# One burst of matmuls for the four heads of a state-space group, behind the chunk's last unit

## The chip, the cores and the metric

The kernel runs on one core of one Trainium2 chip. The metric is device time in microseconds for one execution of the whole program, the median of several runs.

## The reference, cut to what matters

The program computes two blocks of a network on 256 tokens of width 2048 in float32: a first block with a state-space scan (SSD) and a gated mixing branch, and a second block with window attention, a gated recurrence and stick-breaking attention. The change touches the part of the first block in which the scan's output is made. There are 32 heads of 64 columns in 8 groups of four; B and C are shared by a group. Cut down to that part:

```python
CB = einsum('bcqgn,bckgn->bcgqk', Cc, Bc)                  # one matrix per group
Lmat = exp(where(mask, acs_q - acs_k, -inf))               # one per head
y_diag = einsum('bcgqk,bcgrqk,bckgrp->bcqgrp', CB, Lmat, x * dt)
y_off = einsum('bcqgn,bcgrpn,bcqgr->bcqgrp', Cc, h_starts, exp(acs))
y = y_diag + y_off                  # forward, and the same backward in time; both are summed
```

The kernel folds forward and backward direction into one 256 x 256 matrix per head: exponentials of row sums, masked by direction, summed, times CB. A matmul with the head's 64 columns of x then gives y_diag.

## The kernel before, in words

**Chunks and units.** The whole program is a row of chunks (table `PHASES`, L97), each a 512-column block of a weight matrix. A chunk is cut into eight units of 512 KB of weights. A unit goes through four engines: SyncE loads it into `raw` (four slots), ScalarE rounds it to `w_hi` (`hi`, L1238), VectorE makes the rest `w_lo` = raw - `w_hi` (`lo`, L1891), and TensorE multiplies with both (`unit`, L608: 12 matmuls of 512 columns into `acc`). `w_hi` and `w_lo` have four slots as well. So `hi` of a unit waits until TensorE has finished the unit four before it (semaphore `unit_used`), `lo` waits for `hi` (`hi_ready`), the load of the unit four later waits for `lo`, and TensorE waits for `lo` (`lo_ready`).

**What sets the order.** Every engine has its own queue, and the order in it is written out by hand. On TensorE, `chunk` (L690) runs units 0 to 7 and calls a hook behind a unit where a dictionary has one. On ScalarE and VectorE, `split_steps` (L474) runs `hi` or `lo` of the chunk's units 3 to 7 (steps 3 to 7), then of the next chunk's units 0 to 2 (steps 8 to 10), and behind each step the work that the dictionary `mid` has for it; last comes the eviction of the chunk's accumulators. So ScalarE and VectorE are about three units ahead of TensorE. The DMA queues: SyncE issues the weights, ScalarE's queue the row loads below.

**The state-space stage.** Eight chunks in a row carry one group g each beside their weights: U's last two, M's four (a loop of two passes) and S's first two. A group's steps, with c the chunk and x = 0, 1 the pair of heads:

- TensorE, behind unit 0: `ssd_cb` (L881), CB in six matmuls and the state products in six. Behind units 4 and 7 (`Y_HOOK`, L141): `ssd_y(g, x)` (L903), the burst of 16 small matmuls of pair x, which waits for `m_ok`, the pair's finished matrix. Every matmul of a burst appears as two records.
- ScalarE: `rows_load(g, x)` (L1442), two DMAs of 256 KB that copy rows of sums into `ex_a` (x = 0) or `ex_b` (x = 1), after the burst that read that buffer last (`y_done`); `cb_out` (L1436), CB out of PSUM; `exps(g, r)` (L1458), four exponentials for head r, after GpSimd's mask (`masked`); `states_hi` (L1468) for the next group; `gate_out` (L1483), the M and S chunks' eviction.
- GpSimd: per group `mask(g, 0)` and `mask(g, 1)` (L2825), four instructions each, after the rows have landed; then `group(g + 1)` (L2808), the next group's copies of B and C and a product for y.
- VectorE: `y_sum(g - 1)` (L2220), `off_out` (L2191), `states_lo` (L2204) and `heads(g, x)` (L2209): two sums and one product with CB over the pair, after the pair's exponentials (`e_ok`); it raises `m_ok`. The chunk's eviction is `u_out` or `gated`.

TensorE's queue is in order: while `ssd_y` waits, all weight matmuls behind it wait. The same holds for VectorE behind `heads` and for ScalarE behind a wait.

Of the kernel before, what the change touches and what calls it, by code (L numbers as in the profile page):

```python
# [24 lines left out]
RH = HEADS // GROUPS  # L25
# [114 lines left out]
X1_DONE = [1 + max(n for n, (_, p) in enumerate(X1_ORDER) if p == q) for q in range(4)]  # L140
Y_HOOK = (4, 7)  # L141
GATE_BEAT = [-9, -8, -7, -5, -2] + [19 + (19 * n) // 13 for n in range(27)]
# [65 lines left out]
def two_blocks_kernel(nc, ins, out):  # L208
# [168 lines left out]
    with ctx:  # L377
# [225 lines left out]
        def _(pe):  # L603
# [157 lines left out]
            for kind, r, u in PREFIX:  # L761
# [9 lines left out]
                else:  # L771
                    pe.wait_ge(h_ok, u // 2 * 2 + 2)
                    kks = (1,) if u == 0 else range(2)
                    mid = {0: lambda: ada_turn(UPC - 1)} if u == 12 else {}
# [127 lines left out]

            def ssd_y(g, x):  # L903

                pe.wait_ge(m_ok, g * 2 + x + 1)
                if g and x == 0:
                    pe.wait_ge(y_ok, g)
                for r in (2 * x, 2 * x + 1):
                    for t in range(NT):
                        for k in range(NT):  # L910
                            for c in (0, 64):
                                q0 = 384 * k + t * P + c
                                o = nc.tensor.matmul(SB[2][c:c + 64, t * 256 + r * HD:t * 256 + (r + 1) * HD],  # L913
                                                     EX[x][:, r % 2, q0:q0 + 64],
                                                     XH[:, k, bass.ds(g * 256 + r * HD, HD)], start=k == 0, stop=k == NT - 1,
                                                     tile_position=(0, c))
                o.then_inc(y_done, 1)

            def ssd_hooks(g):
                return {0: lambda: ssd_cb(g), Y_HOOK[0]: lambda: ssd_y(g, 0), Y_HOOK[1]: lambda: ssd_y(g, 1)}  # L920

# [313 lines left out]
        def _(act):  # L1235
# [118 lines left out]
            H = lambda f, *a: (lambda: f(*a))  # L1354
# [87 lines left out]
            def rows_load(g, x):  # L1442

                if isinstance(g, int) and g == 0:
                    if x == 0:
                        act.wait_ge(stored, 16)
                        act.wait_ge(sg_ok, 8)
                else:
                    act.wait_ge(y_done, g * 2 + (x - 1))
                h0 = g * 4 + 2 * x  # L1450
# [25 lines left out]
            def ssd_mid(g):  # L1476
                mid = {3: lambda: (rows_load(g, 1), cb_out(g)), 4: H(exps, g, 0), 5: H(exps, g, 1), 7: H(exps, g, 2), 8: H(exps, g, 3)}
                if not isinstance(g, int) or g < 7:
                    mid[6] = H(states_hi, g + 1)
                    mid[9] = H(rows_load, g + 1, 0)  # L1480
                return mid
# [13 lines left out]
            nothing = lambda: None  # L1495
            mid = {3: H(silu_c, 0, 3), 4: H(evict_feat, 28, "C", 1), **{6 + cb: H(silu_c, 1, cb) for cb in range(4)}}
            split_steps(act, hi, "V", cV, 0, mid, H(v_out, 0))
            for j in range(1, 4):
                split_steps(act, hi, "V", cV + j, j, {}, H(v_out, j))
            split_steps(act, hi, "U", cU, 0, {3: v_std}, lambda: [mixed(x) for x in range(4)])  # L1500
            split_steps(act, hi, "U", cU + 1, 1, {3: lambda: [mixed(x) for x in range(4, 8)],
                                                  4: H(rows_load, 0, 0), 6: H(states_hi, 0)}, nothing)
            split_steps(act, hi, "U", cU + 2, 2, ssd_mid(0), nothing)
# [384 lines left out]
        def _(dve):  # L1888
# [331 lines left out]
            def y_sum(g):  # L2220
                dve.wait_ge(y_done, g * 2 + 2)
                y = Y[:, :, bass.ds(g * 256, 256)]
                dve.tensor_tensor(y, SB[2][:].rearrange("p (t e) -> p t e", t=NT), y, ALU.add).then_inc(y_ok, 1)

            def ssd_mid(g):

                first = isinstance(g, int) and g == 0
                mid = {3: lambda: (None if first else y_sum(g - 1), off_out(g, 0), off_out(g, 1)), 5: H(heads, g, 0), 8: H(heads, g, 1)}
                if not isinstance(g, int) or g < 7:
                    mid[7] = H(states_lo, g + 1)  # L2230
                return mid
# [677 lines left out]
```

## Time and profile before

| | before |
|---|---|
| median of 3 runs | 1903.92 us (1903.50 to 1904.76) |
| profiled execution | 1903.63 us, span 1901.4 us |
| TensorE matmul busy | 1878.3 us, 99% of the span |
| VectorE busy | 1258.6 us, 66% |
| ScalarE busy | 980.4 us, 52% |
| GpSimd busy | 143.7 us, 8% |
| mean granted TensorE clock | 0.998 |
| state-space stage (eight chunks, 551.4 to 763.6 us) | 212.2 us |

The span reaches from the first to the last instruction of the profiled execution; its time holds 2.2 us more around it. Busy time of TensorE counts matmuls whose records overlap, so a share of 99% says that matmuls were nearly always in flight, not that none was slower than need be. GpSimd's work lies almost wholly in the state-space stage.

### The profile page before, as it was taken

What the parts mean: (1) busy time and instruction counts of PE and PEld (TensorE: products, weight loads), DVE (VectorE), ACT (ScalarE), POOL (GpSimd) and SP (SyncE); (2) the same over time, 40 slices, a digit from 0 to 9 for tenths busy, and PEclk for the clock granted to TensorE, in tenths of its full rate; (3) what the DMA queues carried; (4) which work ended last, traced back from release to release, by engine and by line L of the source; (5) the groups of instructions that cost most, each with busy time, mean ns of one, the idle gap of its engine ahead of it and who ended that gap; (6) DMA issues with size and microseconds to landing.
All of it is one profiled execution on the core that took longest, in us unless ns stands there. A gap on an engine that the chain in (4) does not pass through costs nothing.

```text
span 1901.4 us, 27389 instructions
## 1 busy us (share of the span) xinstructions
PE 1878.3 (99%) x10392; PEld 1559.4 (82%) x10392; DVE 1258.6 (66%) x1710; ACT 980.4 (52%) x1419; POOL 143.7 (8%) x136
## 2 busy tenths in 40 slices
PE   6999999999999999999999999999999999999999
PEld 3677888998888888888879888888889888888887
DVE  4547655785578888768867877576555556565554
ACT  4234422455565767754346345676454565656642
POOL 0010000000045654000000000000000000000000
PEclk9999999999999999999999999999999999999999
DMA  9953323466657666769966455545556555555554
GB/s 395 415 196 100 102 78 89 122 211 200 196 175 193 200 205 195 265 193 342 345 187 189 136 172 166 157 144 156 187 180 184 168 180 174 171 173 166 174 187 160
DMA packets 193944, 362.56 MB, mean 191 GB/s; under 512 B 11632, under 2 KB 67136, under 8 KB 188576
## 3 DMA queue, kind: packets, MB, share of 16 engines
q1 hardware_dynamic: 184096, 349.36, 57.3%
q10 hardware_dynamic: 8928, 8.47, 2.0%
q0 software_dynamic: 800, 3.08, 0.4%
q8 instruction: 81, 1.33, 0.3%
q14 instruction: 39, 0.32, 0.0%
HBM read 358.70 MB, written 2.16 MB: 190 GB/s over the span
## 4 chain that ended last, share of the span: by engine, by line
PE 94%; DVE 2%; DMA 2%; issue 1%; ACT 0%; SPq 0%; DVEq 0%; ACTq 0%
PE acc L679 55%; PE acc L625 12%; PE acc L660 8%; PE acc L665 4%; PE acc L649 3%; DMA raw_first<-in_ada_units 2%; PE side L734 1%; PE side L625 1%; PE side L913 1%; PE side L1030 1%; DVE conv L2075 1%; PE side L955 1%; PE side L900 1%; PE side L808 1%; DVE w_lo L1893 0%
## 5 line engine op out<-in xcount | busy, mean ns | idle before, releaser
L1893 DVE TENSOR_TENSOR w_lo<-raw,w_hi 128x1024 fp32r<-128x1024 f32 (+1 forms) x551 | 678.0, 1237 | 394.6 <-ACT w_hi L1242 388.2
L1242 ACT CAST w_hi<-raw 128x1024 fp32r<-128x1024 f32 (+1 forms) x544 | 561.6, 1036 | 570.1 <-PE acc L679 395.4
L679 PE MATMUL acc<-w_hi,h_both 128*128 128x512 f32 (+1 forms) x2624 | 828.7, 391 | 0.0
L679 PEld LDWEIGHTS acc<-w_hi,h_both 128*128 128x128 f32 x2624 | 490.9, 188 | 100.8 <-issue 0.8
L679 PE MATMUL acc<-w_lo,h_both 128*128 128x512 f32 (+1 forms) x1312 | 507.7, 387 | 0.0
L679 PEld LDWEIGHTS acc<-w_lo,h_both 128*128 128x128 f32 x1312 | 246.8, 188 | 47.9 <-issue 0.5
L625 PE MATMUL acc<-h_both,w_hi 128*128 128x512 f32 x704 | 221.8, 396 | 1.2 <-DVE w_lo L1893 1.2
L660 PE MATMUL acc<-h_both,w_hi 128*128 128x512 f32 x640 | 162.0, 395 | 0.0
L625 PEld LDWEIGHTS acc<-h_both,w_hi 128*128 128x128 f32 x704 | 130.9, 189 | 35.6 <-issue 7.7
L625 PE MATMUL acc<-h_both,w_lo 128*128 128x512 f32 x352 | 138.1, 392 | 0.0
L660 PEld LDWEIGHTS acc<-h_both,w_hi 128*128 128x128 f32 x640 | 115.1, 189 | 21.1
L679 PE MATMUL acc<-w_hi,g_hi 128*128 128x512 f32 x256 | 101.4, 396 | 0.0
L679 PE MATMUL acc<-w_hi,g_lo 128*128 128x512 f32 x256 | 99.8, 390 | 0.0
L679 PE MATMUL acc<-w_lo,g_hi 128*128 128x512 f32 x256 | 99.7, 389 | 0.0
L649 PE MATMUL acc<-h_both,w_hi 128*128 128x256 f32 x512 | 93.9, 285 | 0.8 <-DVE h_both L2275 0.8
L665 PEld LDWEIGHTS acc<-h_both,w_lo 128*128 128x128 f32 x640 | 87.3, 190 | 6.3
L665 PE MATMUL acc<-h_both,w_lo 128*128 128x256 f32 x640 | 89.2, 282 | 0.0
L649 PEld LDWEIGHTS acc<-h_both,w_hi 128*128 128x128 f32 x512 | 79.8, 192 | 1.6 <-DVE h_both L2275 1.4
L625 PEld LDWEIGHTS acc<-h_both,w_lo 128*128 128x128 f32 x352 | 66.5, 189 | 14.4
L649 PE MATMUL acc<-h_both,w_lo 128*128 128x256 f32 x256 | 72.4, 283 | 0.0
L2075 DVE SCALAR_TENSOR_TENSOR conv<-z_blk,vec_t,conv 128x528 f32<-128x528 f32 (+1 forms) x84 | 58.1, 691 | 5.6 <-DVE conv L2073 0.3
L679 PEld LDWEIGHTS acc<-w_hi,g_hi 128*128 128x128 f32 x256 | 48.1, 188 | 10.6 <-issue 0.5
(402 smaller groups left out, 1880.5 us busy)
## 6 DMA issues: line engine op xcount, KB each, us to landing
raw<-in_w_in SPq DMA_DIRECT2D x176, 512.0 KB, 4.4
raw<-in_w_in_odd SPq DMA_DIRECT2D x128, 512.0 KB, 3.7
raw<-in_w_in_even SPq DMA_DIRECT2D x96, 512.0 KB, 3.7
raw<-in_w_out SPq DMA_DIRECT2D x64, 512.0 KB, 5.2
raw_first<-in_ada_units SPq DMA_DIRECT2D x29, 1024.0 KB, 15.5
gate_w<-in_gate_units SPq DMA_DIRECT2D x32, 512.0 KB, 6.4
raw<-in_w_out_even SPq DMA_DIRECT2D x32, 512.0 KB, 4.6
raw<-in_w_out_odd SPq DMA_DIRECT2D x32, 512.0 KB, 3.9
```

The lines of the kernel that those rows point to most:

```text
L625: o = nc.tensor.matmul(bank[b][:].rearrange("p (a t) -> p a t", a=2), l, r, start=first and kk == 0 and x == 0, stop=last and kk == 1 and ...
L649: o = nc.tensor.matmul(ACC[b][:, (b4 % 2) * SEQ:(b4 % 2 + 1) * SEQ], l, r, start=first and kk == 0 and m == 0 and b4 % 2 == 0, stop=last a ...
L660: nc.tensor.matmul(ACC[b][:].rearrange("p (a t) -> p a t", a=2), pile(WHI[:, s])[:, k, i * P:(i + 1) * P], HBOTH[:, :, 0, 4 * (u % 4) + k, ...
L665: o = nc.tensor.matmul(ACC[b][:, 0:SEQ], pile(WLO[:, s])[:, k, i * P:(i + 1) * P], HHI[:, 0, 4 * (u % 4) + k, :], start=False, stop=u % 4 ...
L679: o = nc.tensor.matmul(ACC[b][:, 0:n], l, r, start=first and kk == 0 and m == 0, stop=last and kk == 1 and m == 2)
L734: o = nc.tensor.matmul(ada_bank(e)[32 * j:32 * j + 32, :], SC[:, 4 * v + j, :], ada_raw(n)[:, j], start=v == 0, stop=v == AW4 - 1, tile_po ...
L808: o = nc.tensor.matmul(SB[d][:, g * 256:(g + 1) * 256], BG[:, t, g, :], XW[:, d, t, g * 256:(g + 1) * 256], start=t == 0, stop=t == NT - 1)
L900: o = nc.tensor.matmul(SB[3 - 2 * t][:].rearrange("p (d e) -> p d e", d=2), l, r, start=x == 0, stop=x == 2)
L913: o = nc.tensor.matmul(SB[2][c:c + 64, t * 256 + r * HD:t * 256 + (r + 1) * HD], EX[x][:, r % 2, q0:q0 + 64], XH[:, k, bass.ds(g * 256 + r ...
L1242: act.copy(WHI[:, u % 4, :, 0:n], RAW[:, u % 4, :, 0:n]).then_inc(hi_ready, 1)
L1893: dve.tensor_tensor(WLO[:, u % 4, :, 0:n], RAW[:, u % 4, :, 0:n], WHI[:, u % 4, :, 0:n].bitcast(F32), ALU.subtract).then_inc(lo_ready, 1)
L2075: seq(dve.scalar_tensor_tensor(v[:, 0:end], z[:, k:k + end], w(k), v[:, 0:end], ALU.mult, ALU.add))
```

## The change

The two bursts of a group become one of 32 matmuls behind the chunk's unit 7, which waits for both pairs' matrices. The row loads of both pairs go out in the chunk's step 3, so pair 0 is no longer loaded at the end of the chunk before. The exponentials move from ScalarE's steps 4, 5, 7, 8 to 6, 7, 8, 9, `states_hi` from 6 to 5; on VectorE the pairs' `heads` move from steps 5 and 8 to 8 and 10, `states_lo` from 7 to 6. `y_done` counts one burst a group instead of two. No arithmetic is added or left out.

```diff
-Y_HOOK = (4, 7)
...
-            def ssd_y(g, x):
+            def ssd_y(g):
 
-                pe.wait_ge(m_ok, g * 2 + x + 1)
-                if g and x == 0:
+                pe.wait_ge(m_ok, g * 2 + 2)
+                if g:
                     pe.wait_ge(y_ok, g)
-                for r in (2 * x, 2 * x + 1):
+                for r in range(RH):
+                    x = r // 2
                     for t in range(NT):
...
-                return {0: lambda: ssd_cb(g), Y_HOOK[0]: lambda: ssd_y(g, 0), Y_HOOK[1]: lambda: ssd_y(g, 1)}
+                return {0: lambda: ssd_cb(g), 7: lambda: ssd_y(g)}
...
-                    act.wait_ge(y_done, g * 2 + (x - 1))
+                    act.wait_ge(y_done, g + 0)
...
-                mid = {3: lambda: (rows_load(g, 1), cb_out(g)), 4: H(exps, g, 0), 5: H(exps, g, 1), 7: H(exps, g, 2), 8: H(exps, g, 3)}
+                mid = {3: lambda: (rows_load(g, 0), rows_load(g, 1), cb_out(g)), 6: H(exps, g, 0), 7: H(exps, g, 1),
+                       8: H(exps, g, 2), 9: H(exps, g, 3)}
                 if not isinstance(g, int) or g < 7:
-                    mid[6] = H(states_hi, g + 1)
-                    mid[9] = H(rows_load, g + 1, 0)
+                    mid[5] = H(states_hi, g + 1)
...
-                                                  4: H(rows_load, 0, 0), 6: H(states_hi, 0)}, nothing)
+                                                  6: H(states_hi, 0)}, nothing)
...
-                dve.wait_ge(y_done, g * 2 + 2)
+                dve.wait_ge(y_done, g + 1)
...
-                mid = {3: lambda: (None if first else y_sum(g - 1), off_out(g, 0), off_out(g, 1)), 5: H(heads, g, 0), 8: H(heads, g, 1)}
+                mid = {3: lambda: (None if first else y_sum(g - 1), off_out(g, 0), off_out(g, 1)), 8: H(heads, g, 0), 10: H(heads, g, 1)}
                 if not isinstance(g, int) or g < 7:
-                    mid[7] = H(states_lo, g + 1)
+                    mid[6] = H(states_lo, g + 1)
```

VectorE in the chunk of group 1 (U's last), before, from the chunk's fifth tile on; `w_lo` rows are `lo`, L2213 to L2218 are `heads`, L2207 is `states_lo`; "x2" is two instructions in a row:

```order
L1893 TENSOR_TENSOR w_lo<-raw,w_hi 128x1024 [waits hi_ready,dve_seq]
L1893 TENSOR_TENSOR w_lo<-raw,w_hi 128x1024 [waits hi_ready]
L2213 TENSOR_TENSOR ex_a<-ex_a 128x2x128 [waits e_ok]
L2214 TENSOR_TENSOR ex_a<-ex_a 128x2x128
L2218 TENSOR_TENSOR ex_a<-ex_a,cb 128x4x256 [waits cbs_ok,dve_seq]
L1893 TENSOR_TENSOR w_lo<-raw,w_hi 128x1024 [waits hi_ready] x2
L2207 TENSOR_TENSOR states_lo<-states,states_hi 128x512 [waits xsum_done]
L1893 TENSOR_TENSOR w_lo<-raw,w_hi 128x1024 [waits hi_ready]
L2213 TENSOR_TENSOR ex_b<-ex_b 128x2x128 [waits e_ok]
L2214 TENSOR_TENSOR ex_b<-ex_b 128x2x128
L2218 TENSOR_TENSOR ex_b<-ex_b,cb 128x4x256 [waits dve_seq]
L1893 TENSOR_TENSOR w_lo<-raw,w_hi 128x1024 [waits hi_ready] x2
```

Behind the second pair stand two more `w_lo`, the next chunk's tiles 1 and 2. The same place with the change:

```order
L1893 TENSOR_TENSOR w_lo<-raw,w_hi 128x1024 [waits hi_ready,dve_seq]
L1893 TENSOR_TENSOR w_lo<-raw,w_hi 128x1024 [waits hi_ready] x2
L2207 TENSOR_TENSOR states_lo<-states,states_hi 128x512 [waits xsum_done]
L1893 TENSOR_TENSOR w_lo<-raw,w_hi 128x1024 [waits hi_ready] x2
L2213 TENSOR_TENSOR ex_a<-ex_a 128x2x128 [waits e_ok]
L2214 TENSOR_TENSOR ex_a<-ex_a 128x2x128
L2218 TENSOR_TENSOR ex_a<-ex_a,cb 128x4x256 [waits cbs_ok,dve_seq]
L1893 TENSOR_TENSOR w_lo<-raw,w_hi 128x1024 [waits hi_ready] x2
L2213 TENSOR_TENSOR ex_b<-ex_b 128x2x128 [waits e_ok]
L2214 TENSOR_TENSOR ex_b<-ex_b 128x2x128
L2218 TENSOR_TENSOR ex_b<-ex_b,cb 128x4x256 [waits dve_seq]
```

The first pair now stands behind the next chunk's tile 0, the second behind its tiles 1 and 2, and the chunk's last piece of work before its eviction is the second pair's product.

ScalarE in the same chunk, before, from the chunk's seventh tile on (`w_hi` rows are `hi`, L1464 `exps`, L1474 `states_hi`, `raw_in` and its number the slot of the tile, so raw_in0 is the next chunk's tile 0):

```order
L1242 CAST w_hi<-raw 128x1024 [waits unit_used,raw_in2]
L1474 CAST states_hi<-states 128x512 [waits yo_done]
L1242 CAST w_hi<-raw 128x1024 [waits unit_used,raw_in3]
L1464 ACTIVATE ex_b<-ex_b,acs 128x256 [waits masked]
L1464 ACTIVATE ex_b<-ex_b,acs 128x128 x2
L1464 ACTIVATE ex_b<-ex_b,acs 128x256
L1242 CAST w_hi<-raw 128x1024 [waits unit_used,raw_in0]
```

With the change, from the next chunk's tile 0 on:

```order
L1242 CAST w_hi<-raw 128x1024 [waits unit_used,raw_in0]
L1464 ACTIVATE ex_b<-ex_b,acs 128x256 [waits masked]
L1464 ACTIVATE ex_b<-ex_b,acs 128x128 x2
L1464 ACTIVATE ex_b<-ex_b,acs 128x256
L1242 CAST w_hi<-raw 128x1024 [waits unit_used,raw_in1]
```

The second pair's exponentials moved from behind the chunk's last tile to behind the next chunk's tiles 0 and 1.

## Rows read from the trace of the kernel before

**Rows 1.** The page: span; busy time of TensorE; chain by engine.

```profile
span 1901.4 us, 27389 instructions
...
PE 1878.3 (99%) x10392; PEld 1559.4 (82%) x10392; DVE 1258.6 (66%) x1710; ACT 980.4 (52%) x1419; POOL 143.7 (8%) x136
...
PE 94%; DVE 2%; DMA 2%; issue 1%; ACT 0%; SPq 0%; DVEq 0%; ACTq 0%
```

**Rows 2.** Windows, the eight chunks of the stage: total us, busy by engine, means.

```profile
sum 212.20, PE 211.87 PEld 173.91 DVE 185.79 ACT 144.60 POOL 118.30; mean PE 26.48 PEld 21.74 DVE 23.22 ACT 18.07 POOL 14.79
```

**Rows 3.** Timeline, TensorE, group 6's second burst: start, duration, instruction.

```profile
732.06 0.61 PE L679 MATMUL acc<-w_hi,h_both 128*128 128x512 f32 x2
...
732.74 0.39 PE L679 MATMUL acc<-w_hi,h_both 128*128 128x512 f32 x1
733.05 1.15 PE L913 MATMUL side<-x_h,ex_b 128*64 128x64 f32 x32
734.14 0.50 PE L679 MATMUL acc<-w_hi,h_both 128*128 128x512 f32 x1
734.47 0.39 PE L679 MATMUL acc<-w_lo,h_both 128*128 128x512 f32 x1
```

**Rows 4.** Timeline, group 4's first product and the burst behind it; idle time in brackets.

```profile
668.38 2.20 DVE L2218 TENSOR_TENSOR ex_a<-ex_a,cb 128x1024 f32<-128x1024 f32 x1
...
670.64 1.15 PE L913 MATMUL side<-x_h,ex_a 128*64 128x64 f32 x32 [0.33 <-DVE ex_a L2218]
```

**Rows 5.** Timeline, ScalarE, group 6: the next chunk's tiles 0 and 2.

```profile
723.75 1.05 ACT L1242 CAST w_hi<-raw 128x1024 fp32r<-128x1024 f32 x1 [0.27 <-PE acc L679]
...
730.50 1.06 ACT L1242 CAST w_hi<-raw 128x1024 fp32r<-128x1024 f32 x1 [1.66 <-PE acc L679]
```

**Rows 6.** Timeline, VectorE: second pair's first and last instruction, groups 3, 6, 7; a `lo`.

```profile
648.58 1.26 DVE L2213 TENSOR_TENSOR ex_b<-ex_b 128x256 f32<-128x256 f32 x1
...
650.21 1.23 DVE L2218 TENSOR_TENSOR ex_b<-ex_b,cb 128x1024 f32<-128x1024 f32 x1
...
726.73 1.51 DVE L2213 TENSOR_TENSOR ex_b<-ex_b 128x256 f32<-128x256 f32 x1
...
729.46 1.22 DVE L2218 TENSOR_TENSOR ex_b<-ex_b,cb 128x1024 f32<-128x1024 f32 x1
...
752.70 0.43 DVE L2213 TENSOR_TENSOR ex_b<-ex_b 128x256 f32<-128x256 f32 x1 [0.17 <-ACT ex_b L1464]
...
753.50 1.22 DVE L2218 TENSOR_TENSOR ex_b<-ex_b,cb 128x1024 f32<-128x1024 f32 x1
...
758.05 1.22 DVE L1893 TENSOR_TENSOR w_lo<-raw,w_hi 128x1024 fp32r<-128x1024 f32 x1 [1.50 <-ACT w_hi L1242]
```

**Rows 7.** Timeline, group 6: second pair's DMA issue; GpSimd's masks and its last copy.

```profile
708.46 0.91 ACTq L1454 DMA_DIRECT2D ex_b<-acs_scratch  x2
...
709.41 2.42 POOL L2831 TENSOR_TENSOR ex_a<-ex_a,con 128x256 f32<-128x256 f32 x2 [6.01 <-DMA ex_a<-acs_scratch]
711.79 1.44 POOL L2834 TENSOR_TENSOR ex_a<-ex_a,con 128x256 f32<-128x256 f32 x2
...
716.73 2.44 POOL L2831 TENSOR_TENSOR ex_b<-ex_b,con 128x256 f32<-128x256 f32 x2 [3.50 <-DMA ex_b<-acs_scratch]
719.12 1.80 POOL L2834 TENSOR_TENSOR ex_b<-ex_b,con 128x256 f32<-128x256 f32 x2
...
727.93 1.22 POOL L2818 TENSOR_TENSOR y<-x_h,bc_small  x1
```

**Rows 8.** DMA queues, 551 to 762 us: ScalarE's queue, packets, MB, share of 16 engines.

```profile
q10 hardware_dynamic: 8160, 7.87, 16.4%
```

**Rows 9.** The kernel's start: TensorE's timeline; windows with the granted clock behind POOL.

```profile
27.02 0.66 PE L742 MATMUL side<-con,ada_rows 128*128 128x128 f32 x4 [1.66 <-DVE ada_rows L1908]
28.97 1.93 PE L734 MATMUL side<-raw_first,c_wide 128*32 128x512 f32 x8 [1.29 <-DMA raw_first<-in_ada_units]
...
28.00:29.00 1.00, 0.03 (x4) 0.04 (x6) 0.85 (x7) 0.32 (x1) 0.00 (x0) 0.51 0.98 410
...
34.00:35.00 1.00, 1.00 (x4) 0.81 (x3) 0.55 (x2) 0.00 (x0) 0.00 (x0) 0.58 0.99 401
```

## The prediction

> **What bounds the kernel now.** I read the page's engine rows and its chain of waits first, then the stage's engine shares by chunk, then TensorE, ScalarE and VectorE in time through one chunk. The first two settle the bound: TensorE is busy 1878.3 us of 1901.4 and holds 94% of the chain [rows 1]. In the stage that the change touches TensorE is busy 211.87 of 212.20 us; a chunk (one group of heads) takes 212.20/8 = 26.5 us, and in one chunk of the eight TensorE stood 0.33 us [rows 2, 4]. VectorE is busy 23.2 of the 26.5 us in the mean [rows 2], so it has little room, and the stage is a pipeline in which VectorE must always be a little ahead. TensorE's instructions follow each other at 0.227 us (three matmuls in 0.68) [rows 3]. So the change can gain only what the small bursts of matmuls cost beyond their own passes, and it loses every microsecond for which TensorE is made to wait.
>
> **What a burst costs, and what one burst instead of two gives back.** In group 6 the last weight matmul starts at 732.74, the second burst at 733.05, the next weight matmul at 734.14, the one after it at 734.47 [rows 3]. Without the burst the last of these would start two steps of 0.227 after the first; so the burst costs 1.73 - 0.45 = 1.28 us. Its own 32 records follow each other at (1.15 - 0.22)/31 = 0.030 us, or 0.96 us in all; the other 0.32 us is the entry and the exit. One burst of 64 keeps the 2 x 0.96 and pays 0.32 once: a gain of 0.32 us a group, 2.5 us for eight. The 0.33 us for which TensorE waited on the first pair in group 4 [rows 4] goes too, since the first pair is then long done. That is 2.9 us of gain at most.
>
> **What it adds: a wait with a floor.** The pair products (`heads`, L2209) are moved from VectorE's steps 5 and 8 to 8 and 10. Step 10 stands behind `lo(c+1, 2)`, the low half of the next chunk's third weight tile, and that behind ScalarE's `hi(c+1, 2)`, which reuses a slot that TensorE leaves free only when unit 6 is done. So the second product cannot begin before TensorE is in its last unit, whatever was ready earlier. The order of VectorE's rows in the change shows just that: two `w_lo` rows between the pairs, none behind the second. In group 6: `hi` starts at 730.50, having waited 1.66 us for TensorE, and ends 1.06 us later, at 731.56 [rows 5]. A `lo` that waits only for its `hi` takes 1.22 us [rows 6], which gives 732.8. Then come the three VectorE instructions of `heads`. They take 754.72 - 752.70 = 2.02 us in group 7, where GpSimd has nothing to do; 651.44 - 648.58 = 2.86 in group 3; 730.68 - 726.73 = 3.95 in group 6 [rows 6]. TensorE starts 0.06 us behind them (670.58 to 670.64) [rows 4]. So the burst can start at 732.81 + the time of `heads` + 0.06, against 733.05 by TensorE's own work: the wait is the time of `heads` less 0.18, **1.84, 2.68 or 3.77 us a group**. The start of `hi` relative to the last unit does not depend on where the first burst stands, so the numbers hold in the changed order.
>
> Which of the three? GpSimd does the masks of both pairs and then the next group's copies. In group 6 the copies ended at 729.15, 8.2 us after the second mask [rows 7]; now the first mask starts later, so the whole row of GpSimd work ends later, near the second product. I take 2.86 us (the middle) for groups 0 to 6 and 2.02 for group 7, behind which no copies come: 7 x 2.68 + 1.84 = 20.6 us. The ends are 8 x 1.84 = 14.7 and 8 x 3.77 = 30.2.
>
> The spread of these three times is VectorE against GpSimd: the same 128x256 sum took about 0.4 us in group 7 and 1.26 in group 3 [rows 6]. The Trainium skill, SBUF — State Buffer, "Who interferes with whom", says that an instruction of VectorE with two inputs in SBUF and one of GpSimd that reads SBUF block each other for a whole instruction, whichever starts first. The trace agrees in kind; by that rule the wait is the short one, 1.84, if GpSimd is through before the second product, and the sum would be 1903.6 + 14.7 - 2.9 = 1915.4.
>
> **What else moves, at no cost.** `states_hi` goes from ScalarE's step 6 to 5 and `states_lo` from VectorE's 7 to 6; both are needed only in the next chunk's first unit and stay ahead of it. Step 3 of ScalarE waits for the end of the last burst before and after, because the second pair's load always did; now all four row DMAs go out there. Behind them on ScalarE stand `cb_out` (which waits for the first unit anyway) and the exponentials. Each weight tile that ScalarE makes behind them still has two or more units before TensorE asks for it. Row loads: no DMA is added, two are later. VectorE's copy of the accumulator and its gate stand behind the second product now; TensorE needs those banks only a chunk later. The next chunk's fourth tile, `lo(c, 3)`, follows them; it is wanted after the burst, three units and the C·B products, so it is hidden behind some 10 us of matmuls (36 of 0.227 are 8.2, the burst 2.0).
>
> **Sum.** Against the profiled execution (1903.63 us, span 1901.4): + 20.6 - 2.5 - 0.3 = +17.8, 1921.4 us. The median of the runs is 0.3 us above the profiled one: **1922 us**. With the ends: 1915 to 1931.
>
> **Rivals.**
> *A. The wait is hidden.* If the second product were done before the last unit ends, only the gain is left: 1903.9 - 2.9 = 1901.0 us, not slower. That asks for `hi`, `lo` and `heads` within the 2.55 us between 730.50 and 733.05 [rows 3, 5]. For it speaks that VectorE reaches step 10 with less queued before it, since both products used to stand in the middle of the chunk. Against it: the shortest the trace has of the three is 1.06 + 1.22 + 2.02 = 4.3 us. It decides at 2.55 us; it would need the tile's slot to be free a unit earlier than the row's wait on TensorE says. 4%.
>
> *B. The rows come late.* All four row DMAs now start together at the chunk's first step. In group 6 the second pair was issued at 708.46, and GpSimd could begin on it at 716.73, 8.27 us later [rows 7]. The masks took 3.82 us for the first pair and 4.19 for the second. From 708.46: the first pair's mask ends 12.1 us later, the second's 16.3 us later, at 724.75, and the exponentials of the second pair may start when `hi(c+1, 0)` is done, at 723.75 + 1.05 = 724.80 [rows 5]. So there is almost no room: if the second pair lands later than 12.1 us behind the issue, each microsecond goes through the exponentials, `hi(c+1, 1)` and `hi(c+1, 2)` into TensorE's wait. For lateness: twice the bytes at once, in the worst case twice 8.27 = 16.5 us. Against: ScalarE's row queue used 16.4% of the engines over 211 us for 7.87 MB, so 1 MB is 4.6 us of all sixteen engines [rows 8], and the weight loads pause while VectorE waits. Halfway, 14.3 us, is 2.2 us late: 8 x 2.2 = 17.6 more, 1939 us. 20%.
>
> *C. The clock falls.* In the kernel's start TensorE stood 1.66 us and, after four short transposes, 1.29 us [rows 9]; the granted clock went to 0.51, and was 0.58 in the mean of the microsecond from 34 us, which puts the rise at about 34.8 [rows 9]. That is the lower level, 1.2 GHz, for the 5.9 us from 28.97 on, half of which, 2.9 us, is lost. A wait of 2.7 us between dense stretches lies between one of these gaps and both together. If each of the eight waits costs 2.9 us more: 1922 + 23 = 1945. The Trainium skill, TensorE: Matmul & The Clock Gate, "HAM oscillation — how this bites in real kernels", has such repeated falls where waits for data part short runs of matmuls; whether a single wait of this length with 24 us of matmuls on each side does it no run here shows. 9%.
>
> **How the numbers follow.** The forecast's case (the floor wait, rows in time) has 66%, A 4%, B 20%, C 9%, 1% for anything faster. The range: the forecast's own ends, 1915 to 1931, less 1 us below for starts of VectorE that overlap, and above up to the near half of B: 1914 to 1936. Left out are A, C and the far half of B, about 2 in 10. A measurement of this kernel tells about 0.2% (3.8 us) from no change. Faster than that needs more than the 2.9 us that there is to gain: 1%. A alone lies within it: 4%. Slower: 95%.
>
> **What would show it.** In the profile of the changed kernel: one row of 64 records for the burst; before it TensorE idle 1.8 to 3.8 us in each of eight chunks, released by VectorE's product of the second pair; that product following directly on a `w_lo`, and this on a `w_hi` that waited for TensorE. Chunks of 28 to 29 us. For B, `ex_b`'s exponentials waiting for GpSimd, and a `w_hi` that waited for no matmul; for C, a granted clock under 1.00 in the stage. Wrong altogether would be a wait before the burst of under 1 us, or time lost anywhere outside the stage.

## The result, and the profile after

The changed kernel takes 1937.23 us (median of four runs, 1935.87 to 1939.76) against 1904.34 us of the kernel before beside it: a ratio of 1.0173, interval 1.0161 to 1.0184. It is slower, as forecast, but by 33 us where 18 were forecast, and 1.2 us above the range. The profiled execution took 1935.87 us, 32.2 more than before's.

The page of the kernel after: span, busy time, chain by engine (before: [rows 1]).

```profile
span 1933.7 us, 27385 instructions
...
PE 1884.9 (97%) x10392; PEld 1568.3 (81%) x10392; DVE 1261.7 (65%) x1710; ACT 979.6 (51%) x1419; POOL 149.8 (8%) x136
...
PE 87%; DVE 4%; DMA 3%; ACT 3%; issue 2%; POOL 1%; SPq 0%; ACTq 0%; DVEq 0%; POOLq 0%
```

TensorE's share of the chain fell from 94% to 87%. Windows of the kernel after, chunk by chunk (length, busy time of TensorE, its loads, VectorE, ScalarE, GpSimd, then the granted clock): the first chunk, the last, and the sum of all eight (before: [rows 2]).

```profile
551.60:582.60 31.00, 27.50 (x173) 22.89 (x172) 23.66 (x24) 16.04 (x27) 16.93 (x14) 0.94 0.65 192
...
767.90:793.80 25.90, 24.23 (x165) 20.16 (x164) 20.38 (x23) 20.24 (x36) 9.03 (x8) 1.00 0.58 177
sum 242.20, PE 217.28 PEld 181.72 DVE 188.30 ACT 144.19 POOL 127.48; mean PE 27.16 PEld 22.71 DVE 23.54 ACT 18.02 POOL 15.93
```

These windows add up to 242.2 us, but the last of them ends 0.9 us behind its burst, where the window of before ends 2.9 us behind the last burst. With the end set alike the eight chunks take 244.2 us instead of 212.2, and 551.3 and 551.4 us pass before the first C·B product: of the 32.2 us, 32.0 are lost in the stage. Seven chunks last 30.6 to 31.2 us at a granted clock of 0.94 or 0.95. TensorE's timeline of the kernel after shows the burst as two rows, one for each pair: groups 5 and 7.

```profile
731.12 1.97 PE L913 MATMUL side<-x_h,ex_a 128*64 128x64 f32 x32 [3.28 <-DVE ex_b L2218]
732.88 1.60 PE L913 MATMUL side<-x_h,ex_b 128*64 128x64 f32 x32
...
790.82 1.15 PE L913 MATMUL side<-x_h,ex_a 128*64 128x64 f32 x32 [1.67 <-DVE ex_b L2218]
791.80 1.10 PE L913 MATMUL side<-x_h,ex_b 128*64 128x64 f32 x32
```

Before each burst TensorE stands: 3.02 to 3.69 us in seven groups, 1.67 in the last, 24.9 us in all. The forecast's term was 20.6. In the seven groups the burst's own rows are longer too (here 1.97 and 1.60 us instead of 1.15 and 1.10): the clock. A window of two microseconds inside group 0's burst, and one of four around group 7's:

```profile
578.00:580.00 2.00, 2.00 (x26) 1.79 (x23) 1.69 (x2) 0.00 (x0) 0.00 (x0) 0.50 0.00 0
...
789.00:793.00 4.00, 2.33 (x66) 2.12 (x66) 3.82 (x6) 3.60 (x8) 0.00 (x0) 1.00 0.72 234
```

0.50 is the lower of TensorE's two levels, 1.2 instead of 2.4 GHz. So the 32.2 us are 24.9 of waits, less 2.9 of gain, and some 10.2 of lower clock, if the gain is what was forecast (the clock's part is here what is left over). Whether the waits came from where the forecast put them, and whether the clock's part can be had back, was for the experiments.

What ends last in front of the burst is in the chain of the kernel after, here through group 5 (start, duration, what):

```profile
700.39 3.39 PE side L913 x64
...
704.60 5.88 DMA ex_a<-acs_scratch
...
710.55 1.62 POOL ex_a L2831 x2
...
713.01 1.73 POOL ex_a L2834
...
715.35 1.28 ACT L1464
...
720.48 0.95 ACT w_hi L1242
...
722.62 0.62 DVE ex_a L2213
...
727.92 1.21 DVE w_lo L1893
...
729.84 1.24 DVE ex_b L2218
731.12 0.90 PE side L913 x11
```

In this group the chain does not come from `hi(c+1, 2)`, as forecast, but from the burst of the group before: the row loads of both pairs wait until that burst has let go of the buffers (before, only the second pair's did), and behind them follow landing, the first pair's masks and exponentials, the pairs' products, the next burst. It is a loop from burst to burst. Its last part is slowed by a neighbour: timelines of GpSimd, VectorE and ScalarE, kernel after, group 5.

```profile
714.69 3.40 POOL L2831 TENSOR_TENSOR ex_b<-ex_b,con 128x256 f32<-128x256 f32 x2
718.06 2.88 POOL L2834 TENSOR_TENSOR ex_b<-ex_b,con 128x256 f32<-128x256 f32 x2
...
723.81 2.21 DVE L2218 TENSOR_TENSOR ex_a<-ex_a,cb 128x1024 f32<-128x1024 f32 x1
725.94 3.19 DVE L1893 TENSOR_TENSOR w_lo<-raw,w_hi 128x1024 fp32r<-128x1024 f32 x2
729.05 0.41 DVE L2213 TENSOR_TENSOR ex_b<-ex_b 128x256 f32<-128x256 f32 x1
...
725.16 1.06 ACT L1242 CAST w_hi<-raw 128x1024 fp32r<-128x1024 f32 x1
```

The first pair's product takes 2.21 us instead of 1.22, two `lo` 3.19 instead of 2.35, while GpSimd, done with its masks at 720.9, runs the copies behind them up to 726.9; the second pair's product, with GpSimd idle, is short (2.0 us in all). What made the wait longer stands ahead of the second product in VectorE's queue, not in it; ScalarE's cast of the tile in front of it (725.16) was done 1.7 us before VectorE came to it. In group 4 VectorE came to that `lo` on time, at 695.44, but there the copies slow it and the second product as well (the first of the product's three rows takes 1.25 us instead of 0.41, all three 2.84 instead of 2.0):

```profile
694.37 1.04 ACT L1242 CAST w_hi<-raw 128x1024 fp32r<-128x1024 f32 x1
...
693.92 3.64 DVE L1893 TENSOR_TENSOR w_lo<-raw,w_hi 128x1024 fp32r<-128x1024 f32 x2
697.49 1.25 DVE L2213 TENSOR_TENSOR ex_b<-ex_b 128x256 f32<-128x256 f32 x1
```

In all eight groups the cast of the next chunk's tile 2 began 2.33 to 2.68 us before TensorE was through with its last unit. Group 7, behind which no copies come, has the wait of 1.67 us.

### The profile page after: what moved, and what is told of

Its sections match the earlier page's. It is cut to its first block, busy times and chain, and to the rows that moved or that the text cites. A ratio compares the mean times of both kernels' runs of the same rounds, so it can differ in the third digit from the quotient of the medians.

```text
span 1933.7 us, 27385 instructions
## 1 busy us (share of the span) xinstructions
PE 1884.9 (97%) x10392; PEld 1568.3 (81%) x10392; DVE 1261.7 (65%) x1710; ACT 979.6 (51%) x1419; POOL 149.8 (8%) x136
## 4 chain that ended last, share of the span: by engine, by line
PE 87%; DVE 4%; DMA 3%; ACT 3%; issue 2%; POOL 1%; SPq 0%; ACTq 0%; DVEq 0%; POOLq 0%
PE acc L678 49%; PE acc L624 12%; PE acc L659 8%; PE acc L664 4%; PE acc L648 3%; DMA raw_first<-in_ada_units 2%; PE side L913 1%; ACT w_hi L1242 1%; DVE w_lo L1893 1%; PE side L733 1%; PE side L624 1%; PE side L1030 1%; DVE conv L2075 1%; PE side L955 1%; DMA ex_a<-acs_scratch 1%
## 6 DMA issues: line engine op xcount, KB each, us to landing
raw_first<-in_ada_units SPq DMA_DIRECT2D x29, 1024.0 KB, 15.3
```

## Experiments

All are compared with the kernel before on the same chip (1903.9 to 1905.0 us). Four runs of edits to the changed kernel came first.

**VectorE's products two steps earlier.**

```diff
-8: H(heads, g, 0), 10: H(heads, g, 1)}
+7: H(heads, g, 0), 8: H(heads, g, 1)}
```

> The changed kernel with VectorE's two pair products at steps 7 and 8 instead of 8 and 10; ScalarE's order, the row loads and the single burst stay. My theory: the time was lost by where the second product stands in VectorE's queue (behind the next chunk's tiles 1 and 2), not by the single burst or the late row loads. At step 8 the floor lies two units (5.4 us) earlier, but step 8 stands behind ScalarE's exponentials of heads 2 and 3, which ScalarE has in steps 8 and 9; so VectorE waits for ScalarE and a wait of 0 to 1 us a group is possible. Expected 1901 to 1906 us, granted clock in the stage 1.00. Rival B (the row loads together are too late): the wait stays at 2 us or more a group and the time above 1920, whatever VectorE's order. Rival: one burst of 64 records costs by itself (its records slow down without any wait in front): time near 1912, burst rows longer than 2.3 us with no idle time ahead.

Measured: 1922.21 us, ratio 1.0085 (1.0071 to 1.0099). 15 us came back, not 33; neither my theory nor a rival held whole. The waits are 0.74 to 3.01 us, 15.3 in all. Group 4's rows of ScalarE, GpSimd and TensorE in this kernel:

```profile
679.05 1.50 ACT L1464 ACTIVATE ex_a<-ex_a,acs 128x256 f32<-128x256 f32 x4 [3.30 <-POOL ex_a L2834]
...
672.63 3.46 POOL L2831 TENSOR_TENSOR ex_a<-ex_a,con 128x256 f32<-128x256 f32 x2 [16.61 <-DMA ex_a<-acs_scratch]
676.05 2.86 POOL L2834 TENSOR_TENSOR ex_a<-ex_a,con 128x256 f32<-128x256 f32 x2
...
690.50 1.48 PE L913 MATMUL side<-x_h,ex_a 128*64 128x64 f32 x32 [2.24 <-DVE ex_b L2218]
```

ScalarE now waits 3.3 us for the first mask. It does so for 0.67 to 3.38 us in seven groups, where in the changed kernel it waited 0.43 and 1.23 us in two: with VectorE's place moved, the loop of the rows becomes the limit.

**One step earlier for the second product alone.**

```diff
-8: H(heads, g, 0), 10: H(heads, g, 1)}
+8: H(heads, g, 0), 9: H(heads, g, 1)}
```

> The changed kernel with VectorE's second pair product one step earlier, behind the next chunk's tile 1 instead of tile 2 (steps 8 and 9). My theory: the floor moves one unit (2.72 us) earlier and one low half of 1.2 to 1.7 us leaves the queue ahead of it, so the waits of 3.0 to 3.7 us shrink to 0 to 1 us a group, the granted clock stays at 1.00 in the stage; 1902 to 1909 us. Rival B (rows late): the wait shrinks by no more than 1 us a group, 1920 us or above.

Measured: 1928.03 us, 1.0117 (1.0092 to 1.0142), waits of 1.9 to 3.9 us in seven groups, none in the last. The expectation failed in the same way.

**TensorE kept at work while it would wait**, by three matmuls that nobody reads:

```diff
             def ssd_y(g):
+                pe.wait_ge(cbs_ok, g + 1)
+                keep_busy(SB[0], 512, 3)
                 pe.wait_ge(m_ok, g * 2 + 2)
```

> The changed kernel with three float32 matmuls of 512 columns, whose result is not used, ahead of the burst's wait, so that TensorE works for some 2.6 of the 3.3 us that it would stand. Theory: of the 32 us lost, some 9 to 10 are the lower clock behind seven of the eight waits. With the clock kept up the first seven bursts take 2.25 us again as the eighth did, and the time falls by about 8 to 9 us (group 7, whose wait was only 1.7 us, gives 1 back): 1927 to 1929 us, granted clock 0.99 to 1.00 in the stage. Rival: the bursts were slow for another reason (reads of the matrices that VectorE has just written, say): granted clock and burst rows aside, the time stays at 1936 to 1938.

Measured: 1934.06 us, 1.0155 (1.0139 to 1.0170). TensorE's timeline of this kernel, group 4:

```profile
694.75 2.73 PE L758 MATMUL side<-con 128*128 128x512 f32 x6
698.23 1.15 PE L915 MATMUL side<-x_h,ex_a 128*64 128x64 f32 x32 [0.75 <-DVE ex_b L2220]
```

Seven of eight bursts have their short rows again, so the lower clock was what stretched them. But only 3.2 of the 10.2 us came back: added matmuls and remaining waits together are 8 x 2.73 + 9.2 = 31.1 us, against 24.9 us of waits. A burst that ends sooner does not bring the next one sooner by as much: from a burst's end to the next one's start it took 27.3 us in the mean in the changed kernel and 27.8 here. A sum that adds the clock's share as if it stood alone overstates what it is worth.

**GpSimd's copies cut to 8 columns** (`group`, L2808, for groups 1 to 7; most of their C times B input is left out).

```diff
+w = SEQ if first else 8
-pool.tensor_copy(T_[:, 0, :], BT[:, bass.ds(g, 1), :])
+pool.tensor_copy(T_[:, 0, 0:w], BT[:, bass.ds(g, 1), 0:w])
```

> The changed kernel with GpSimd's copies of B and C for groups 1 to 7, and the difference made of them, cut to 8 of 256 columns; so it leaves out most of the input of C times B in seven groups, and its time is that of a kernel with almost no copies. Theory: GpSimd's copies run beside VectorE's first pair product and the low halves behind it, and they make VectorE's queue ahead of the second product late (first product 3.4 us instead of 2.0); without them groups 0 to 6 behave like group 7, where no copies come: waits of 1.7 to 2.0 us instead of 3.0 to 3.7, clock at 1.00. 1937 less 7 x 1.6 less 9 of clock: 1913 to 1919 us. Rival: VectorE's queue is late for another reason (ScalarE's exponentials after the masks): waits still 3 us or more, 1932 to 1938 us.

Measured: 1927.43 us, 1.0112 (1.0094 to 1.0130): 10 us back, some 20 expected. The four runs spread from 1922.67 to 1931.55 us, and the profiled one is the slowest. In it four waits are 1.61 to 1.87 us and one 2.19, but groups 0, 2 and 5 stay at 2.88, 3.16 and 4.07. In these three ScalarE stood for the first mask (0.94, 2.61 and 2.60 us); group 5:

```profile
712.27 1.28 ACT L1464 ACT_TABLE_LOAD   x1 [2.60 <-POOL ex_a L2835]
...
726.25 1.98 PE L913 MATMUL side<-x_h,ex_a 128*64 128x64 f32 x32 [4.07 <-DVE ex_b L2218]
```

So there is more than one limit, and they lie close together. The next runs take them apart.

**The floor alone**, in the kernel before: only the second product moves.

```diff
-5: H(heads, g, 0), 8: H(heads, g, 1)}
+5: H(heads, g, 0), 10: H(heads, g, 1)}
```

> The kernel before with one edit: the second pair's product at VectorE's step 10 instead of 8; two bursts, row loads and exponentials stay as they were. It measures the place in the queue (the floor of the prediction) by itself: waits of 1.8 to 2.7 us before each second burst, 1904 plus 8 times that, 1919 to 1926 us, with the clock kept if waits of this length do not lower it. Rival: the floor is not there (the tile's slot comes free earlier than thought) and only the loop of rows cost time: 1904 to 1908 us.

Measured: 1916.99 us, 1.0068 (1.0053 to 1.0084), granted clock 0.998. Group 3, ScalarE's cast of the next chunk's tile 2, VectorE behind it, TensorE:

```profile
655.86 1.05 ACT L1242 CAST w_hi<-raw 128x1024 fp32r<-128x1024 f32 x1 [1.66 <-PE acc L679]
...
656.95 1.23 DVE L1893 TENSOR_TENSOR w_lo<-raw,w_hi 128x1024 fp32r<-128x1024 f32 x1 [0.74 <-ACT w_hi L1242]
658.09 0.42 DVE L2213 TENSOR_TENSOR ex_b<-ex_b 128x256 f32<-128x256 f32 x1
...
660.16 1.15 PE L913 MATMUL side<-x_h,ex_b 128*64 128x64 f32 x32 [1.62 <-DVE ex_b L2218]
```

This is the prediction's chain, link by link: cast, low half, product, burst, 4.3 us. The wait is 1.61 to 1.67 us in every one of eight groups, 13.1 us in all, and the clock stays up. The time lies 2 us under the expected range, since each wait is shorter than the 1.8 us that the range began with.

**A second pair of row buffers**, so that the loads need not wait for the burst (its room is taken from the stored B and C; groups 1 to 7 copy columns of x in their place). In this and all later runs GpSimd's loop over the groups is also written out.

```diff
-EX = [at("ex_a", 160, ...), at("ex_b", 172.5, ...)]
+EX = [[at("ex_a", 160, ...), at("ex_b", 172.5, ...)], [at("ex_a2", 112, ...), at("ex_b2", 118, ...)]]
...
-act.wait_ge(y_done, g + 0)
+act.wait_ge(y_done, g + -1)
```

> The changed kernel with a second pair of row buffers (groups take them in turn), so that a group's row loads go out in step 3 without waiting for the burst before; VectorE's products stay at steps 8 and 10. The room is taken from the stored B and C: groups 1 to 7 copy the same number of columns from x instead, so their C times B is not the reference's; nothing is added or left out in time. New theory: in the changed kernel a closed loop sets the pace, burst, row loads, masks, exponentials, pair products, next burst, some 27 us long beside the burst, because the loads wait for the burst's end. With the loop cut only the place of the second product is left: waits of 1.8 to 2.7 us before the bursts, clock mostly kept, 1917 to 1923 us. Rival: VectorE's queue ahead of the second product is late because GpSimd works beside it; then the waits stay at 3 us or more, 1930 to 1937 us.

The same with the products at steps 7 and 8 (as in the first run):

> As the run with a second pair of row buffers, and VectorE's products at steps 7 and 8. With both the loop cut and the second product two units earlier nothing should make TensorE wait: bursts of 64 records directly behind the last weight matmul, granted clock 1.00, and the gain of one burst instead of two is left: 2.5 to 2.9 us under the kernel before, 1901 to 1903 us. Rival: a third limit (ScalarE's four exponentials between its casts, or VectorE's load by itself) keeps waits of 0.5 us or more: 1906 to 1912 us.

Measured: 1924.47 us, 1.0103 (1.0088 to 1.0119), with the products where the change has them, and 1911.88 us, 1.0043 (1.0030 to 1.0057), with steps 7 and 8. The first lies 1.5 us above its range; the second misses its own by 9 us and lies in its rival's, with waits of 0.41 to 1.98 us in seven groups. Which limit is left in the second was not taken apart. The loop was shortened, not cut: step 3 of ScalarE stands behind its eviction of the chunk before. In the first of the two, around 665 us:

```profile
663.72 0.60 ACT L1493 ACTIVATE gate_tmp<-acc 128x512 f32<-128x512 f32 x1 [0.26 <-ACT gate_tmp L1493]
...
665.22 0.93 ACTq L1457 DMA_DIRECT2D ex_a<-acs_scratch  x2
```

The loads go out at 665.2, during the burst of 664.4, a good microsecond before its end; at 692.6, in the next chunk, some 3 us before it. In this run waits of 2.1 to 3.4 us alternate with waits of 1.6 to 1.7.

**One burst and nothing else.** With second buffers for both pairs, every load, exponential and product goes back to where the kernel before has it.

```diff
-8: H(heads, g, 0, p), 10: H(heads, g, 1, p)}
+5: H(heads, g, 0, p), 8: H(heads, g, 1, p)}
...
-mid = {3: lambda: (rows_load(g, 0, p), rows_load(g, 1, p), cb_out(g)), 6: H(exps, g, 0, p), 7: H(exps, g, 1, p),
+mid = {3: lambda: (rows_load(g, 1, p), cb_out(g)), 4: H(exps, g, 0, p), 5: H(exps, g, 1, p),
```

> Second row buffers as before (groups 1 to 7 copy x in place of B and C), and every load, exponential and pair product at the step where the kernel before has it (VectorE steps 5 and 8, first pair's load in step 9 of the chunk before, second pair's in step 3). Of the change only the single burst of 64 records behind unit 7 is left. Theory: no wait, and what one burst instead of two gives back, 0.32 us a group and the single wait of 0.33 us: 1904.3 - 2.9 = 1901.4 us (1900.5 to 1902.5). Rival: one burst gives nothing back (64 records cost what 2 x 32 do), 1903.5 to 1905 us; or the second pair's rows, still loaded in step 3, are late for a burst at unit 7: 1906 us or more.

Measured: 1900.71 us, 0.9985 (0.9976 to 0.9994); the profiled execution took 1900.72 us, 2.9 less than before's 1903.63. Bursts of 64 records with no idle time ahead: the gain side of the prediction's sum is shown. That it fits to the tenth is in part luck. A chunk takes 26.10 us instead of 26.47, so one burst instead of two gives 0.37 us where 0.32 were forecast, and the wait in group 4 cost 0.41: 3.4 us in the stage. About 0.4 us more than before had passed when the stage began.

**Rows truly early, products at 8 and 10.** Three kernels, with the four loads in step 9, 4 and 10 of the chunk before; the last of them:

```diff
-mid = {3: lambda: (rows_load(g, 0, p), rows_load(g, 1, p), cb_out(g)), ...
+mid = {3: lambda: cb_out(g), ...
+    mid[10] = lambda: (rows_load(g + 1, 0, 1 - p), rows_load(g + 1, 1, 1 - p))
```

> The run with a second pair of row buffers (groups 1 to 7 again copy x in place of B and C), with the loads of both pairs moved from the chunk's step 3 to step 9 of the chunk before. In the earlier run with second buffers the loads went out only 3 to 8 us earlier, since step 3 stands behind ScalarE's eviction of the chunk before; here they go out some 30 us ahead of their burst. Theory: with the rows truly early, the place of the second product behind the next chunk's tile 2 is all that is left, and it costs what it cost alone in the kernel before, 1.6 to 1.7 us a group: 1904.3 - 2.9 + 8 x 1.64 = 1914.5 us (1913 to 1917), granted clock 1.00. Rival: the waits of 3 us and more come from VectorE and GpSimd meeting in this order of work, whatever the rows: 1920 to 1926 us.

> As the run with second row buffers and early loads (groups 1 to 7 copy x in place of B and C), but the four loads are issued in step 4 of the chunk before, where no exponentials stand, instead of step 9. In the run with step 9 ScalarE was held for some 3 us by issuing the four loads just ahead of the cast of the next chunk's tile 2, so that cast itself came about 1 us late and the waits were 2.4 us and more. Theory: with rows early and nothing in front of the cast, the second product's place costs 1.6 to 1.7 us in every group, the granted clock stays at 1.00, and 1904 - 2.9 + 8 x 1.64 = 1914 us (1913 to 1917) is left. Rival: waits of 2.3 us and more remain, 1920 us or above, so the merged order has a limit of its own beside the rows.

> As the two runs with second row buffers and early loads (groups 1 to 7 copy x in place of B and C), with the four loads issued in step 10 of the chunk before, behind ScalarE's cast of the next chunk's tile 2. With step 9 the issues (some 3 us of ScalarE) stood in front of that cast; with step 4 GpSimd's masks fell into the stretch in which VectorE is busy without a gap, its low halves took 1.5 to 1.7 us instead of 1.14, and VectorE's own queue became the limit. In step 10 the rows land in the stretch in which VectorE waits for the C times B products, so masks and copies should be through before VectorE's dense stretch. Theory (three limits close together: the second product's place, the rows' chain from burst to burst, VectorE's queue slowed by GpSimd): with the last two out of the way only the first is left, waits of 1.6 to 1.7 us, clock 1.00, 1904 - 2.9 + 8 x 1.64 = 1914 us (1913 to 1917). Rival: a fourth limit, waits of 2.3 us and more, 1920 us or above.

Measured: 1929.69 us (1.0129, 1.0114 to 1.0145), 1930.53 us (1.0140, 1.0125 to 1.0156) and 1916.98 us (1.0068, 1.0052 to 1.0085). The first two failed, each by a limit of its own. In step 9 the issues hold ScalarE's queue ahead of the cast on which the second product hangs; its rows in group 2:

```profile
633.30 1.09 ACTq L1457 DMA_DIRECT2D ex_b<-acs_scratch  x1
634.51 1.05 ACT L1243 CAST w_hi<-raw 128x1024 fp32r<-128x1024 f32 x1 [1.04 <-PE acc L679]
```

The page's releaser names TensorE, but the chain of this kernel runs from 631.03 through ScalarE's exponentials and the four issues into that cast. In step 4 the rows land just when VectorE begins its dense stretch, and from there to the burst VectorE's queue is the whole chain; VectorE and GpSimd in group 3:

```profile
653.96 3.44 DVE L1897 TENSOR_TENSOR w_lo<-raw,w_hi 128x1024 fp32r<-128x1024 f32 x2
657.32 0.96 DVE L2217 TENSOR_TENSOR ex_a<-ex_a 128x256 f32<-128x256 f32 x1
...
653.44 2.88 POOL L2835 TENSOR_TENSOR ex_b<-ex_b,con 128x256 f32<-128x256 f32 x2
656.27 2.61 POOL L2838 TENSOR_TENSOR ex_b<-ex_b,con 128x256 f32<-128x256 f32 x2
```

In step 10 the four issues stand behind the cast, most of the masks run while VectorE waits for the C·B products, the copies are over before the second product, and the waits are 1.61 to 1.67 us in all eight groups, 13.1 us in all, granted clock 0.998. One of its bursts:

```profile
659.78 1.15 PE L914 MATMUL side<-x_h,ex_a 128*64 128x64 f32 x32 [1.62 <-DVE ex_b L2222]
```

The execution is 2.3 us above -2.9 + 13.1; about 2 of them were lost before the stage (its first C·B product starts at 553.4, in seven other profiled runs at 551.3 to 551.8 and in six at 553.0 to 554.6), for a cause that stays open. So the floor is the same 13.1 us with one burst or two, and what the changed kernel lost beyond it, the clock included, goes when the rows come early at a place that hurts neither ScalarE's cast nor VectorE's dense stretch.

**A kernel that keeps the gain.** The order of the kernel before, one burst for groups 1 to 7, and a second buffer for the first pair only; it is split over 3 KB where B of groups 0 to 2 was and 3 KB of free space.

```diff
+EX2 = at("ex_a2", 42, [P, 2, 19584])[:, :, 17920:17920 + 768]
+ex_of = lambda x, p: EX2 if p and not x else EX[x]
...
+return {0: lambda: ssd_cb(g), 7: lambda: ssd_y(g, (0, 1))}
```

> A kernel that computes all of it: the order of the kernel before (products at steps 5 and 8, loads in step 9 and 3), one burst of 64 records behind unit 7 for groups 1 to 7, the two bursts kept for group 0, and a second buffer for the first pair's rows alone, used by groups 2, 4 and 6. Its two halves lie where B of groups 0 to 2 was and in free space. Theory: as with second buffers for both pairs, no wait before the bursts, and 7 x 0.32 + 0.33 = 2.6 us are gained against the kernel before: 1901.4 us (1900.5 to 1902.5). Rival: the second pair's rows, loaded only after the last burst, come too late for some groups and eat the gain: 1904 us or more.

Measured: 1902.06 us, 0.9988 (0.9979 to 0.9997), no wait before any burst. It beats both kernels, the one before by about 2 us.

## Why the prediction was right in its sign and wrong in its size

- **The bound and the gain: right.** TensorE bounds the stage, and one burst instead of two gives 2.9 us back; the run with nothing else changed measured 2.9 between the profiled executions and 3.1 between the medians.
- **The floor: right in its mechanism, too high in its price.** The place behind the next chunk's tile 2 costs 1.64 us a group, measured twice by itself. The prediction had 1.84, 2.68 and 3.77 and took the middle one. By itself the second product is always the short one (2.01 us), since GpSimd is through by then; the last 0.2 us are a cast 0.1 us earlier and a `lo` of 1.14 us from start to start instead of 1.22. The Trainium skill, SBUF — State Buffer, "Who interferes with whom", which gave the short case, fits these two runs. The stretched rows agree with it in kind: two `lo` took 3.44 us beside the masks and 2.35 alone.
- **The step that failed: a `lo` that waits only for its `hi`.** The prediction wrote that the start of `hi` does not depend on where the first burst stands, and that held: it began 2.33 to 2.68 us before TensorE was through in the changed kernel, 2.62 to 2.69 in the run with the floor alone. But it then let `lo` and the second product follow at once. In groups 0 to 6 VectorE came late to that `lo` or was slow at it. The first pair's product and the two `lo` between the products took 6.0 to 6.6 us, where the rows alone take 2.0 and 2.35, and in groups 1, 2 and 4 the second product took 2.85 us instead of 2.01. The neighbour is GpSimd, whose copies had come to lie there. In [rows 7] they end 3.9 us before the second burst; in group 5 of the changed kernel they end 0.9 us before TensorE is through. They come late because the first pair's rows now go out only in step 3, from group 1 on behind the last burst, a move that the prediction counted among those at no cost; with the rows early, in step 10, the copies are through in time and the floor is left. The prediction did see GpSimd's work drift towards the second product, but charged that product alone. Together this made the waits 24.9 us instead of the floor's 13.1. It is not the only limit: where the copies were cut or the products moved, ScalarE's wait for the first mask took over in some groups.
- **Rival B: the right place, the wrong link.** The prediction saw that the rows had "almost no room", and then asked only whether the DMAs land late. They did not: in group 5 the second pair's landed 5.5 to 6.7 us after their issues, where 12.1 would have been too late. What came late was behind them. The four mask rows took 10.4 us from 710.55 to 720.94, where [rows 7] gave 3.82 and 4.19. The check of the room also left out ScalarE's work on the first pair, which in the new order stands between its mask and `hi(c+1, 0)`: 5.6 us from 714.74 to 720.38, among them a table load of 1.28 us that the kernel before has too. B's sign, exponentials of the second pair that wait for GpSimd, showed in groups 1, 2 and 4 with 0.19 to 0.87 us. I had taken the durations of GpSimd from a place where VectorE had gaps. And I called 12.1 us "room" in a loop that closes on itself, where lateness in one group starts the next one late.
- **Rival C: it happened, at 9%, and the sum had nothing for it.** The clock fell behind seven of eight waits. With one burst and no wait a chunk takes 26.10 us; the seven stretches from burst to burst took 10.5 us more than that and their waits, 1.5 us each instead of 2.9. The Trainium skill, TensorE: Matmul & The Clock Gate, "HAM oscillation — how this bites in real kernels", tells of such repeated falls, and here a single wait of 3 us in 31 is enough. Keeping TensorE busy, which removed six of the seven falls, gave only 3.2 us of it back.
- **What the profile was to show.** TensorE idle before all eight bursts, released by the second pair's product: right (1.67 to 3.69 us). Chunks of 28 to 29 us: wrong, 31. That the product follows a `w_lo` and this a `w_hi` which waited for TensorE: this failed in seven groups, where the cast had no wait ahead of it. It was not late for that; but in group 5 its `lo` began at 727.92, 1.7 us after the cast's end. That gap alone told that another limit was at work.

By the measured terms the 32.2 us are 13.1 of floor, 11.8 of VectorE's lateness and 10.2 of lower clock, less 2.9 of gain. The prediction's own sum with the measured floor would be 1903.6 - 2.9 + 13.1 = 1913.8 us, below the range. That its 1922 lay nearer the result is luck: the floor was priced 7.5 us too high, and that stood in for part of the two terms that it had at nothing.

## What to carry to other kernels

Before merging two bursts that read different buffers, follow each buffer once round: who fills it, who waits for its release, and whether the way from release to next use still fits into one round. An engine that has gaps at one place of a round and none at another gives two durations for the same instruction, so take a duration from the place where the instruction will stand. And when a single edit gives back only half, look for the second limit before doubting the first: here the floor, ScalarE's wait for masks and VectorE's queue lay within some 2 us of one another.

## What the runs showed of the hardware

- Ten kernels, the one with added matmuls left aside, have 78 waits before a burst of 64 records or a second burst. Behind the 41 of 0.41 to 1.98 us no burst was stretched (rows over 1.15 and 1.10 us); behind the 18 of 2.13 to 2.69 us twelve were; behind the 19 of 2.86 to 4.07 us all were. The lower clock then began in the burst's first or second row and had mostly passed some 4 us later (group 0 of the changed kernel: 0.50 from 578 to 580, 1.00 from 582).
- Issuing a row load took 0.38 to 1.09 us of ScalarE's queue in the stretch shown for step 9. The four in a row ahead of the cast made it 0.7 us late and a wait of 1.6 us one of 2.4.
- The same two mask sums took 1.43 us with VectorE idle (second buffers, 699.40) and 3.40 beside its low halves (changed kernel, 714.69); the low halves were slowed at the same time, from 1.2 to 1.7 us each.
